# A decoder layer on eight cores: heads in pairs in phase order, bias tables from the host, casting loads, conv input beside the last pair

## The chip, the cores and the metric

One Trainium2 chip with its 8 cores, one program on all of them. The metric is the device time of the slowest core in microseconds. Core c works on half c % 2 of prompt c // 2 (1024 of 2048 positions) and on 4 of the 32 sample sequences (4 new tokens each). No core talks to another: what a second half needs of the first it computes itself.

## The reference

```python
h = rms_norm(x, norm_pre); z = h @ w_in           # 2048 -> 7680
q, k, v, g_att, c_a, c_b, g_conv = split(z)       # 12 heads x 128 each; conv parts 512 each
# attention, for (window, dilation) in ((128,1), (512,4), (2048,16)):
s = q . k[t - j*dilation] * 128**-0.5 + rel_bias[bucket(j*dilation)]   # j = 0..128, causal
o, lse = softmax(s) @ v, logsumexp(s)             # the three merged by softmax over their lse
# conv: u = c_a * sigmoid(c_b); depthwise causal conv, width 31; LayerNorm; silu; 512x512; + bias
y = concat(att * silu(g_att), c * silu(g_conv)) @ w_out
out = x + rms_norm(y, norm_post)
```

Further outputs are the new key/value cache (for the prompts k and v themselves; for the samples the old cache shifted by the 4 new rows) and the last 30 conv inputs. A sample token attends to 2048 cached rows and the new ones.

## The kernel before, in words

The program is a list `S` of steps, made in one order; each engine's program walks the same list and does its part of every step, so the order of `S` is the order on each engine. Semaphore targets are worked out while the list is made (`Sig`, `Ring`, `bank`); `fence` steps separate the stages, since tiles of different stages share addresses.

1. Setup: small loads; the bias of the samples comes from 44 small matmuls on one-hot tables (L1008), the bias of the prompts from a one-hot matmul, stored to a DRAM scratch `gscr`.
2. Normalization: 17 tiles of 128 positions (8 of the first half "c", 8 own "o", 1 sample) through a ring of four `xt` tiles; square sum on ACT, power on POOL, scaling on DVE (`hb`), 16 turns on PE (L1019), evictions to `hT` (the transposed input, 2064 columns).
3. Conv module: per block of 128 channels a pair of projections, then the 31 taps as matmuls with a diagonal `Dg` (L1040, 512 columns; L1042, samples) that DVE builds (L1369); LayerNorm over the channels by matmuls with ones (L1050, L1055) and DVE (L1387 reciprocal, L1391); the gates.
4. Twelve heads. `proj_steps` of head n is woven with `attn_steps` of head n-1. A head's projections (L989, 16 matmuls each) have channels on the partitions; weights come in halves of 512 KB from SP to `wst` (L952) and POOL casts them to a ring of three `wbf` (L1523). V is turned to time on the partitions, once for each of the 37 blocks of the three patterns (L1076); k and v are turned in f32 for the output (L1084, L1088), copied to `kst` (ring of two) and stored by ACT's queue (L1252, `kvo`). The bias table of each head is loaded with a skewed read from `gscr` (`Th`, L1217) and flipped by a matmul in f32 (L1070). Scores (L1095) read q and k with steps 1, 4 and 16; DVE adds the table (L1425, L1430), ACT exponentiates, L1108 and L1109 sum values and denominators per pattern in banks 4 to 7, and `merge` adds the patterns (L1441), divides and gates.
5. The old cache is copied DRAM to DRAM in 64 pieces of 1.5 MB from POOL's queue (`copy_some`, L1519, `kvs`), from the conv module to head 9.
6. `w_out` is loaded in 32 pieces through the two `wst` and cast by DVE and ACT to `woutb`, which takes the place of `hT`.
7. Last stage: 28 cache tiles of 128 rows (`ck`, f32, ring of two; cast on ACT, POOL and DVE), twelve key turns each (L1118), scores and values of 4 columns (L1128, L1141) in banks 2 and 3; every fourth step one output tile of 64 matmuls (L1154) in banks 4 to 7, its norm, the residual `xr`, and the store from ACT's queue.

## Time and profile before

| what | value |
|---|---|
| median of 3 runs | 2032.3 us (2016.2 to 2051.89) |
| profiled execution, slowest core (5) | span 2048.9 us; the page gives no other time of it |
| spans of the eight cores | 1966.7 to 2048.9 us |
| busy: PE, DVE, ACT, POOL | 1220.7, 614.3, 432.3, 235.6 us |
| DMA | 281.89 MB, mean 138 GB/s |

A span runs from a core's first to its last instruction. Busy times of engines overlap, so they don't add up to the span; what an engine waits for is in the chain of waits. MB count what the DMA engines moved: a copy from DRAM to DRAM is counted once there, and in the memory traffic as a read and a write.

### The profile page before, as it was taken

What the parts mean: (1) busy time and instruction counts of PE and PEld (TensorE: products, weight loads), DVE (VectorE), ACT (ScalarE), POOL (GpSimd) and SP (SyncE); (2) the same over time, 40 slices, a digit from 0 to 9 for tenths busy, and PEclk for the clock granted to TensorE, in tenths of its full rate; (3) what the DMA queues carried; (4) which work ended last, traced back from release to release, by engine and by line L of the source; (5) the groups of instructions that cost most, each with busy time, mean ns of one, the idle gap of its engine ahead of it and who ended that gap; (6) DMA issues with size and microseconds to landing.
All of it is one profiled execution on the core that took longest, in us unless ns stands there. A gap on an engine that the chain in (4) does not pass through costs nothing.

```text
span 2048.9 us, 22908 instructions; the slowest of 8 cores (1966.7 to 2048.9 us)
## 1 busy us (share of the span) xinstructions
PE 1220.7 (60%) x8406; PEld 677.4 (33%) x8406; DVE 614.3 (30%) x964; ACT 432.3 (21%) x779; POOL 235.6 (12%) x287
## 2 busy tenths in 40 slices
PE   4546875782928393929393939397692116555564
PEld 3423432331414242414242415154451113233332
DVE  1821124200232424332333232333524232222223
ACT  1810101110312121212121212131322311122121
POOL 0621100111101010101010101011000000000000
PEclk9987996886969697969696969698895557766676
DMA  4768510467686837776766666633204575376631
GB/s 122 251 168 178 136 43 1 89 131 184 142 157 134 170 130 166 149 148 148 148 159 136 146 150 153 143 93 90 70 22 133 187 198 163 110 213 172 171 143 57
DMA packets 175160, 281.89 MB, mean 138 GB/s; under 512 B 7006, under 2 KB 160222, under 8 KB 164987
## 3 DMA queue, kind: packets, MB, share of 16 engines
q1 hardware_dynamic: 139390, 151.52, 26.6%
q0 software_dynamic: 3072, 100.47, 23.4%
q10 hardware_dynamic: 32589, 28.43, 5.2%
q8 instruction: 70, 1.15, 0.2%
q14 instruction: 39, 0.32, 0.1%
HBM read 258.95 MB, written 122.13 MB: 186 GB/s over the span
## 4 chain that ended last, share of the span: by engine, by line
PE 49%; DMA 27%; DVE 10%; ACT 6%; issue 5%; ACTq 2%; POOL 1%; SPq 0%; DVEq 0%; POOLq 0%
PE bank L989 28%; DMA Th<-gscr 8%; DMA kvo<-kst 8%; PE bank L1154 7%; DMA wst<-wout 3%; DMA wst<-win 3%; DMA ck<-ckv 3%; PE bank L1040 3%; PE bank L1070 2%; ACT kbs L1284 2%; PE bank L1095 2%; PE bank L1076 1%; DVE yo L1491 1%; PE bank L1118 1%; DVE yo L1495 1%
## 5 line engine op out<-in xcount | busy, mean ns | idle before, releaser
L989 PE MATMUL bank<-hT,wbf 128*128 128x512 bf16 (+2 forms) x3776 | 646.1, 324 | 22.7 <-POOL wbf L1523 11.1
L989 PEld LDWEIGHTS bank<-hT,wbf 128*128 128x128 bf16 x3776 | 300.7, 98 | 347.0 <-issue 52.9
L1523 POOL CAST wbf<-wst 128x1024 bf16<-128x1024 f32 x120 | 124.2, 1054 | 432.4 <-PE bank L989 287.9
L1070 PE MATMUL bank<-Th,jf 128*128 128x512 f32 (+1 forms) x48 | 34.8, 880 | 207.0 <-DMA Th<-gscr 207.0
L1154 PE MATMUL bank<-woutb,mixT 128*128 128x512 bf16 (+1 forms) x576 | 144.4, 418 | 1.5 <-DVE mixT L1478 1.4
L1118 PE MATMUL bank<-identb,kbs 128*128 128x128 bf16 x336 | 44.7, 305 | 155.5 <-ACT kbs L1284 148.1
L1108 PE MATMUL bank<-Pt,Vb 128*128 128x64 bf16 (+2 forms) x456 | 70.5, 231 | 109.4 <-ACT Pt L1263 79.9
L1430 DVE SCALAR_TENSOR_TENSOR bank<-bank,Tt 128x256 f32<-128x256 f32 (+1 forms) x252 | 77.8, 361 | 174.8 <-PE bank L1095 174.4
L1070 PEld LDWEIGHTS bank<-Th,jf 128*128 128x128 f32 x48 | 14.1, 324 | 222.6 <-issue 222.6
L1154 PEld LDWEIGHTS bank<-woutb,mixT 128*128 128x128 bf16 (+1 forms) x576 | 59.7, 105 | 82.2 <-issue 26.2
L1118 PEld LDWEIGHTS bank<-identb,kbs 128*128 128x128 bf16 x336 | 31.4, 134 | 167.8 <-issue 167.8
L1402 DVE CAST kT<-bank 128x512 bf16<-128x512 f32 (+1 forms) x60 | 35.1, 586 | 161.2 <-PE bank L989 161.2
L1108 PEld LDWEIGHTS bank<-Pt,Vb 128*128 128x128 bf16 x456 | 40.8, 103 | 123.7 <-issue 119.8
L1088 PE MATMUL bank<-identf,vf 128*16 128x128 f32 x12 | 4.3, 358 | 128.2 <-DVE kst L1415 128.1
L1095 PE MATMUL bank<-qT,kT 128*128 128x64 bf16 (+2 forms) x444 | 80.5, 309 | 0.0
L1444 DVE RECIPROCAL ad<-ad 128x1024 f32<-128x1024 f32 x12 | 78.6, 6553 | 1.2
L1406 DVE COPY vf<-bank 128x512 f32<-128x512 f32 (+1 forms) x36 | 18.6, 519 | 190.1 <-ACT vT L1236 190.1
L1263 ACT ACTIVATE Pt<-bank 128x384 bf16<-128x384 f32 (+3 forms) x108 | 52.4, 485 | 102.2 <-DVE bank L1430 102.2
L1040 PE MATMUL bank<-upb,Dg 128*128 128x512 bf16 x248 | 61.3, 412 | 19.6 <-DVE Dg L1369 19.6
L1109 PE MATMUL bank<-Pt,onesb 128*128 128x64 bf16 (+2 forms) x456 | 72.3, 233 | 0.0
L1415 DVE COPY kst<-bank 128x512 f32<-128x512 f32 x24 | 16.5, 687 | 167.8 <-DMA kvo<-kst 151.4
L1462 DVE COPY kts<-bank 128x512 bf16<-128x512 bf16 x84 | 35.6, 424 | 96.2 <-PE bank L1118 96.1
(132 smaller groups left out, 1365.5 us busy)
## 6 DMA issues: line engine op xcount, KB each, us to landing
kvs<-ckv POOLq DMA_DIRECT2D x60, 1536.0 KB, 14.6
wst<-win SPq DMA_DIRECT2D x120, 512.0 KB, 6.9
ck<-ckv SPq DMA_DIRECT2D x16, 1536.0 KB, 8.8
ck<-ckv SPq DMA_DIRECT2D x48, 384.0 KB, 11.2
wst<-wout SPq DMA_DIRECT2D x32, 512.0 KB, 4.5
kvo<-kst ACTq DMA_DIRECT2D x48, 256.0 KB, 2.8
xt<-xc SPq DMA_DIRECT2D x8, 1024.0 KB, 8.7
xt<-xo SPq DMA_DIRECT2D x8, 1024.0 KB, 6.1
```

Of the source, the lines that this page charges most:

```text
L989: ins = h.matmul(bk(s.b)[:, 0:s.n], wbf[s.w.j][:, k, :], hT[:, k, s.t0:s.t0 + s.n], start=(k == 0), stop=(k == 15))
L1040: ins = h.matmul(bk(g.b), Dg[:, k, :], upb[s.i][:, g.t0 + k:g.t0 + k + 512], start=(k == 0), stop=(k == 30))
L1070: h.matmul(bk(g.b)[:, 0:g.n], jf, Th[:, g.c0:g.c0 + g.n], start=True, stop=True).then_inc(g.pe[0], 1)
L1095: ins = h.matmul(bk(s.sb)[:, c:c + n], kT[s.i][:, ks:ks + 127 * kstp + 1:kstp], qT[s.i][:, qs - 1024:qs - 1024 + (n - 1) * qst + 1:qst], s ...
L1108: h.matmul(bk(nb)[:, dd:dd + m], Vb[s.i][:, vi, :], Pt[s.pi][:, c0:c0 + m], start=(nb not in begun), stop=True, skip_group_check=True)
L1109: ins = h.matmul(bk(db)[:, dd:dd + m], onesb, Pt[s.pi][:, c0:c0 + m], start=(db not in begun), stop=True, skip_group_check=True)
L1118: ins = h.transpose(bkb(g.b)[:, 128 * hh:128 * hh + 128], kbs[:, 128 * hd:128 * hd + 128], identb)
L1154: ins = h.matmul(bk(4 + n4)[0:s.rows, :], mixT[:, c, t0:t0 + s.rows], woutb[:, c, 512 * n4:512 * n4 + 512], start=(c == 0), stop=(c == 15))
L1263: ins = h.activation(Pt[s.pi][:, c0:c0 + n], bk(s.sb)[:, c0:c0 + n], AF.Exp)
L1430: h.scalar_tensor_tensor(bk(s.sb)[:, c:c + n], bk(s.sb)[:, c:c + n], SCALE, Tt[s.i][:, s.pat, tc0:tc0 + n], ALU.mult, ALU.add).then_inc(s. ...
L1444: h.reciprocal(ad, ad).then_inc(s.rec[0], 1)
L1523: h.tensor_copy(wbf[s.j][:, 8 * s.half:8 * s.half + 8, :], wst[s.i]).then_inc(s.cast[0], 1)
```

## The change

Nearly every function is written anew. What is computed stays; this is what differs:

- **Weights.** The host lays `w_in` out in 30 units of 256 columns (two heads or two channel blocks). A unit comes as two DMAs from POOL's queue that cast to bf16 on the way (L1714) into a ring of three units. `w_out` (L1720, into the place of `hTc` and `hTo`), the pointwise weights and the cache tiles (L1735, `kbs`, `vbs`, ring of three) come by casting loads on the same queue too.
- **Bias tables.** The host makes the tables, mask included, for both kinds of half (`tb`, 12 x 128 x 960) and for the samples. SP loads one of 0.49 MB for each head (L1091).
- **Order.** The own tiles are normalized first, with 15 projections of pair 0 between the tiles (`fill`). Then come six pairs of heads: the gates of pair p and q and k of pair p+1 are woven with the attention of both heads of p; behind them stand the key turns (L1239) and V of p+1. The conv module is no stage of its own ahead of the heads: its input projections stand beside the attention of the last pair, gates, taps and LayerNorm behind it.
- **k and v.** Own positions are projected with time on the partitions (L1141, 256 columns: two heads), evicted to `st` (ring of three), stored from ACT's queue (L1418) and cast for use. Keys are then turned in bf16. V of all 16 blocks goes to a DRAM scratch (`vscr`, L1429, ACT's queue) and comes back by phase: V2 (0.79 MB, L1099) and V3 (1.05 MB, L1103) on SP's queue.
- **Attention.** q and k are evicted in phase order (position mod 4 first), so patterns are read with step 1 or 4. All three patterns add up in banks 4 to 7 (L1189, L1204, L1208), with no merge between; a bias add is one DVE instruction of up to 512 columns. Silu is tanh and a multiply, the factors 0.5 put elsewhere.
- **The cache copy** moves from POOL's to SP's queue (L1094): nine pieces for a pair, the rest at the end of the list.
- **Conv.** Diagonals in two halves, LayerNorm sums over channel blocks on DVE and ACT with one matmul each.
- **Last stage.** Output tiles go bank by bank (0 to 3), with about three cache steps (turn, score, value, in banks 4 to 7) behind each bank of 16 matmuls; residual loads and stores are on SP's queue.

The diff, cut to its core:

```diff
-    bg = [(b, r0, min(128, 2044 - r0)) for b in range(4) for r0 in range(0, 2044, 128)]
...
+    units = []
+    for p in range(6):
+        units += [("q", p, p), ("k", p, 6 + p), ("v", p, 12 + p), ("g", p, 18 + p)]
+    units += [("cb", 0, 26), ("ca", 0, 24), ("cb", 1, 27), ("ca", 1, 25), ("cg", 0, 28), ("cg", 1, 29)]
+    wring = Ring(3)
...
+    def V_steps(p):
+        return [VO(p, 0), VO(p, 1), VO(p, 2), BW(p, 2), VO(p, 3), VC(p, 3), BW(p, 3), VC(p, 2), VC(p, 1), BW(p, 1),
+                VC(p, 0, True), BW(p, 0)]
...
+    for p in range(6):
+        A, after_A = attention(p)
+        F = [G_(2 * p, 0), G_(2 * p, 1), G_(2 * p + 1, 0), G_(2 * p + 1, 1), GS(p)]
+        n = p + 1
+        if p < 5:
+            F += [Q(2 * n, 0), Q(2 * n, 1), KC(2 * n, 0), KC(2 * n, 1), KO(n, 0), KO(n, 1), KO(n, 2), KO(n, 3),
+                  Q(2 * n + 1, 0), Q(2 * n + 1, 1), QS(n), KC(2 * n + 1, 0), KC(2 * n + 1, 1)]
+            weave(F, A)
+            copy_some(4)
+            weave([KT(2 * n), KT(2 * n + 1), KVS(n, True), KS(n)] + V_steps(n), after_A)
+            flush()
+            copy_some(5)
+        else:
...
+            F += conv_in()
+            weave(F, A)
+            copy_some(4)
+            later = after_A
...
+    weave(M[:n_out], [])
+    weave(M[n_out:], CS)
+    for n4 in range(4):
+        out_bank(8, n4)()
+    copy_some(len(bg))
...
+            elif s.kind == "w":
+                e.wait_all(s.need)
+                for q in range(2):
+                    h.dma_start(out=wbf[s.j][:, 8 * q:8 * q + 8, :],
+                                in_=win_d[s.u, :, 2048 * q:2048 * q + 2048].rearrange("p (k c) -> p k c", k=8)).then_inc(s.ready[q][0], 16)
```

How the instructions move, at three places. First PE at the start of head 2's projections before (Th is the skewed bias table, vf the f32 values for the store):

```order
L1084 MATMUL bank<-identf,vf 128x128 x4
L1088 MATMUL bank<-identf,vf 16x128
L1070 MATMUL bank<-Th,jf 128x512
L1070 MATMUL bank<-Th,jf 128x256
L1095 MATMUL bank<-qT_101,kT_103 128x128
L1095 MATMUL bank<-qT_101,kT_103 128x256
L989 MATMUL bank<-hT,wbf_63 128x512 x16
L1095 MATMUL bank<-qT_101,kT_103 128x256 x2
L989 MATMUL bank<-hT,wbf_63 128x512 x16
L1108 MATMUL bank<-Pt_119,Vb_107 128x128
L1109 MATMUL bank<-Pt_119,onesb 128x128
```

and after, in the first head's attention of pair 0, where the second pattern begins (V_86 is V2, L1165 its scores, hTo the own half of the input):

```order
L1165 MATMUL bank<-qT_71,kTp_74 128x128
L1189 MATMUL bank<-Pt_91,Vn 128x2x32
L1189 MATMUL bank<-Pt_91,onesb 128x2x32
L1189 MATMUL bank<-Pt_91,Vn 128x2x32
L1189 MATMUL bank<-Pt_91,onesb 128x2x32
L1144 MATMUL bank<-hTo,wbf_68 128x16 x32
L1165 MATMUL bank<-qT_71,kTp_74 128x128
L1165 MATMUL bank<-qT_71,kTp_74 128x256
L1165 MATMUL bank<-qT_71,kTp_74 128x128
L1189 MATMUL bank<-Pt_92,V_86 128x128
L1189 MATMUL bank<-Pt_92,onesb 128x128
L1189 MATMUL bank<-Pt_92,V_86 128x256
```

The table's turn and the f32 turns are gone; the first instruction with V_86 is the one that needs V back from DRAM.

Second, the copies. Before, the last of them stand on POOL between the weight casts of the heads:

```order
L1523 CAST wbf_62<-wst_60 128x1024
L1519 DMA kvs<-ckv 32x12288 x2
L1532 COPY sgs_all<-sg_104 128x16
L1519 DMA kvs<-ckv 32x12288
L1535 CAST vs_new<-ksm 16x128
L1523 CAST wbf_63<-wst_59 128x1024
L1523 CAST wbf_63<-wst_60 128x1024
L1519 DMA kvs<-ckv 32x12288
L1526 COPY qs_all<-qT_101 128x16
L1523 CAST wbf_61<-wst_59 128x1024
L1523 CAST wbf_61<-wst_60 128x1024
L1519 DMA kvs<-ckv 32x11904
```

After, the end of SP's program (yo is the output tile, xr the residual):

```order
L1125 DMA y<-yo_140 128x2048
L1121 DMA xr_137<-xs 16x2048
L1125 DMA y<-yo_141 128x2048
L1125 DMA ys<-yo_140 16x2048
L1094 DMA kvs<-ckv 32x12288 x14
L1094 DMA kvs<-ckv 32x11904
```

The last 15 of the 64 copies moved behind the store of the last output tile; the program's end waits for them.

Third, PE in the last stage before, around one output tile:

```order
L1118 MATMUL bank<-identb,kbs 128x128 x12
L1128 MATMUL bank<-qs_all,kts_129 128x4 x12
L1141 MATMUL bank<-pts_131,vbs_127 128x4 x12
L1146 MATMUL bank<-pts_131,onesb 128x48
L1154 MATMUL bank<-woutb,mixT 128x512 x64
L1118 MATMUL bank<-identb,kbs 128x128 x12
L1128 MATMUL bank<-qs_all,kts_128 128x4 x12
L1141 MATMUL bank<-pts_132,vbs_126 128x4 x12
L1146 MATMUL bank<-pts_132,onesb 128x48
```

and after (hTc and hTo hold w_out there):

```order
L1321 MATMUL bank<-pts_61,vbs_134 128x4 x12
L1326 MATMUL bank<-pts_61,onesb 128x48
L1296 MATMUL bank<-identb,kbs_130 128x128 x12
L1306 MATMUL bank<-qs_all,kts_135 128x4 x12
L1334 MATMUL bank<-hTc,mixT 128x512 x8
L1334 MATMUL bank<-hTo,mixT 128x512 x8
L1321 MATMUL bank<-pts_60,vbs_132 128x4 x12
L1326 MATMUL bank<-pts_60,onesb 128x48
L1296 MATMUL bank<-identb,kbs_131 128x128 x12
L1306 MATMUL bank<-qs_all,kts_136 128x4 x12
L1334 MATMUL bank<-hTc,mixT 128x512 x8
```

An output tile was 64 matmuls in one piece between groups of cache tiles; now 16 of them stand between single cache steps, the score of a tile (L1306) right behind its turn (L1296).

## Rows read from the trace of the kernel before

**Rows 1.** The page, its head and the busy time of each engine
```profile
span 2048.9 us, 22908 instructions; the slowest of 8 cores (1966.7 to 2048.9 us)
...
PE 1220.7 (60%) x8406; PEld 677.4 (33%) x8406; DVE 614.3 (30%) x964; ACT 432.3 (21%) x779; POOL 235.6 (12%) x287
```

**Rows 2.** Busy by stage: us, PE, PEld, DVE, ACT, POOL, clock, DMA share, GB/s
```profile
0.00:33.00 33.00, 20.91 (x94) 19.45 (x94) 3.28 (x15) 0.00 (x0) 1.09 (x10) 1.00 0.15 32
33.00:114.00 81.00, 30.64 (x272) 26.71 (x272) 52.56 (x69) 52.81 (x69) 39.56 (x17) 1.00 0.69 230
114.00:182.00 68.00, 36.45 (x261) 17.61 (x261) 5.36 (x14) 3.21 (x9) 13.25 (x15) 0.84 0.82 189
182.00:306.00 124.00, 98.02 (x643) 46.52 (x643) 22.70 (x19) 10.31 (x23) 15.13 (x16) 0.87 0.47 108
306.00:366.00 60.00, 30.09 (x67) 12.60 (x68) 25.18 (x29) 12.51 (x17) 0.00 (x0) 0.67 0.01 2
366.00:404.00 38.00, 35.74 (x223) 16.14 (x221) 6.71 (x11) 4.92 (x11) 7.14 (x8) 0.98 0.53 111
404.00:1556.00 1152.00, 739.27 (x5027) 408.90 (x5027) 362.03 (x555) 251.01 (x484) 127.06 (x195) 0.83 0.59 133
1556.00:1640.00 84.00, 14.98 (x109) 10.26 (x109) 23.54 (x46) 23.15 (x34) 0.00 (x0) 0.50 0.58 185
1640.00:2049.00 409.00, 214.63 (x1712) 119.16 (x1712) 112.95 (x208) 74.39 (x133) 32.39 (x28) 0.68 0.52 153
```

**Rows 3.** The page, the chain that ended last, by line
```profile
PE bank L989 28%; DMA Th<-gscr 8%; DMA kvo<-kst 8%; PE bank L1154 7%; DMA wst<-wout 3%; DMA wst<-win 3%; DMA ck<-ckv 3%; PE bank L1040 3%; PE bank L1070 2%; ACT kbs L1284 2%; PE bank L1095 2%; PE bank L1076 1%; DVE yo L1491 1%; PE bank L1118 1%; DVE yo L1495 1%
```

**Rows 4.** The same chain in order of time: start us, us, what
```profile
681.71 17.08 DMA kvo<-kst
701.67 15.84 DMA Th<-gscr
...
1462.39 2.98 DMA kvo<-kst
1468.22 7.16 DMA Th<-gscr
```

**Rows 5.** Busy time over a middle and a late head, columns as in rows 2
```profile
1100.00:1199.00 99.00, 62.20 (x428) 34.49 (x428) 32.27 (x50) 21.62 (x42) 11.49 (x19) 0.83 0.65 153
1380.00:1460.00 80.00, 65.25 (x449) 37.51 (x448) 33.61 (x52) 22.40 (x43) 9.05 (x13) 0.89 0.25 71
```

**Rows 6.** Timeline of PE in a late head: start us, us, line, operation
```profile
1380.83 1.15 PE L1095 MATMUL bank<-qT,kT 128*128 128x64 bf16 x8
...
1424.10 0.55 PE L989 MATMUL bank<-hT,wbf 128*128 128x16 bf16 x16
...
1426.35 10.52 PE L989 MATMUL bank<-hT,wbf 128*128 128x512 bf16 x48
```

**Rows 7.** DMA queues, 404 to 1340 us: packets, MB, share of 16 engines
```profile
q0 software_dynamic: 2624, 85.55, 43.2%
q1 hardware_dynamic: 79024, 39.84, 17.2%
```

**Rows 8.** DMA queues, 36 to 86 us, the loads of x
```profile
q1 hardware_dynamic: 1809, 13.22, 80.1%
```

**Rows 9.** DMA queues, 1650 to 2045 us, the last stage
```profile
q1 hardware_dynamic: 5792, 52.56, 47.2%
```

**Rows 10.** The output tensor kvo, from issue to landing
```profile
DMA to landing us min/median/max: 2.3/2.8/20.4
```

**Rows 11.** Groups of instructions of the conv module, shapes kept apart
```profile
L1040 PE MATMUL bank<-upb,Dg 128*128 128x512 bf16 x248 | 61.3, 412 | 19.6 <-DVE Dg L1369 19.6
...
L1391 DVE TENSOR_TENSOR sq<-cf,mean 128x1040 f32<-128x1040 f32 x4 | 5.0, 1242 | 5.7 <-ACT cact L1208 5.6
...
L1387 DVE RECIPROCAL rstd<-rstd 128x512 f32<-128x512 f32 x2 | 6.7, 3353 | 2.9 <-ACT rstd L1205 2.9
```

**Rows 12.** The page, memory traffic
```profile
HBM read 258.95 MB, written 122.13 MB: 186 GB/s over the span
```

More of the change, by code:

```diff
@@ L427, in x3 @@
-        s.xT = g.pe
+        s = X[ti]
+        t = add("x3", ti=ti, x=s, b=4 + 2 * (ti % 2))
+        t.pe = [pe_x.next() for _ in range(2)]
+        s.pe = t.pe[1]
+        t.ev = (a_hT.next(), v_hT.next())
+        t.need = [bank(t.b + q, t.ev[q]) for q in range(2)]
+        x_ev[ti] = t.ev
+    D = {hd: Step("head", hd=hd, i=hd % 3, vos={}, vcs={}) for hd in range(12)}
+    kq_free = [()] * 3
+    sg_free = [()] * 2
+    st_ring = Ring(3)
+    stores = []
+    Kb_free = ()
+    ksb_free = ()
@@ new lines, in GS, with f, staged @@
+    def GS(p):
+        def f():
+            nonlocal sgt_free
+            w = U["g", p]
+            s = project("gs", "o", [(16 * x, 16, w, 128 * x, 1024) for x in range(2)], [w], sgt_free, p=p)
+            s.th = a_th.next()
+            s.out = v_g.next()
+            s.need = bank(s.b, s.out)
+            sgt_free = (s.out,)
+            flush()
+            done_with([w])
+        return f
+    def staged(s, after):
+        s.i, s.sneed = st_ring.next()
+        s.out = a_st.next()
+        s.need = bank(s.b, s.out)
+        s.after = after
+        s.cast = v_cast.next()
+        flush()
+        def f():
+            t = add("store", s=s)
+            t.done = [d_st[s.i].next() for _ in range(2 if s.use == "kvs" else 1)][-1]
+            st_ring.freed[s.i] = (s.cast, t.done)
+        stores.append(f)
@@ L435, in build @@
             x3(it - 2)
[L437 to L451 removed]
+            for f in fill.get(it - 2, ()):
+                f()
@@ L1121, in pe_program @@
                 b = s.b
[L1122 to L1124 removed]
+                e.wait_all(new_end)
+                if s.ct < 7:
+                    e.wait_all(s.c.kt)
                 e.wait_all(s.need)
```

2376 lines of the change are left out of this document (1236 added, 1140 removed).

## The prediction

> **What bounds the kernel now.** I first read the span and the busy sums [rows 1]: 2048.9 us on the slowest core and PE busy for 60% of it. No time of the profiled execution beside its span is given; the median of the three runs, 2032.3 us, is 0.8% below it, so the sum is made against the span and the median is taken 0.8% lower. Busy time by stage [rows 2] shows where PE is not busy: normalization 81 us (PE 31), the conv module to 404 us, the twelve heads 1152 us (PE 739), the load of w_out 84 us (PE 15), cache attention with the output 409 us (PE 215). The clock column says the same: 0.50, the 1.2 GHz level, where PE waits for w_out, and 0.83 and 0.68, mixtures of the two levels, in the heads and in the last stage. The chain of waits [rows 3] names what PE waits for: besides projections, 8% each for the bias table's load (Th<-gscr) and the key/value store (kvo<-kst). In order of time [rows 4] a head in the middle pays 17.08 + 15.84 us for these two, a late one 2.98 + 7.16. The difference is traffic: a head takes 99 us while the cache is copied (DMA share 0.65) and 80 us when the copies are over (0.25) [rows 5]. So the heads are bound by PE work plus two exposed transfers that the background copy makes longer.
>
> **Prices.** At 2.4 GHz, 48 matmuls of 512 columns take 10.52 us, so a projection of 16 takes 3.5 us, and 16 of 16 columns 0.55 us [rows 6]. Transfers: the copy DRAM to DRAM moves 85.55 MB in 936 us at a share of 43.2%, that is 85.55/(0.432 x 936) = 211 GB/s if it had the engines to itself; the weight and store rows beside it 247 GB/s [rows 7]. Loads with 8 KB rows: 13.22/(0.801 x 50) = 330 GB/s [rows 8]. Cache and residual loads in the last stage: 52.56/(0.472 x 395) = 282 GB/s [rows 9].
>
> **The change, part by part.**
> Removed from PE: the turn of the bias table (48 matmuls), the V turns by position class, the f32 turns for the store, and with them both exposed waits. Keys and values now come out of the projection with time on the partitions and are stored as they are. What is late next is the V path through DRAM.
> 1. Normalization. x (16.8 MB) and four weight units (8.4 MB) at 330 GB/s: 76 us, plus 8 us to the first tile and 8 us for the last tile's chain: 92 us, against 114 now [rows 2]. Fifteen projections (52 us) lie beside it. Not less, since these bytes must come; if the ring of four x tiles limits as before (81 us for 17), the same.
> 2. Rest of pair 0: seven projections and the 16-row one, 8 x 3.5 = 28 us.
> 3. A pair on PE: 24 x 3.5 = 84; 64 small matmuls 2.2; the 16-row keys and values 3.5; key turns 1; attention of two heads 2 x 15,360 columns at 3.5 us per 8,192 = 13, plus 2 for matmuls with a stride (eight of 64 columns, stride 16, take 1.15 us now [rows 6] against 0.22 by columns): 106 us. A pair on DMA: nine copies of 1.573 MB at 211 GB/s 67 us; 8.4 MB of weights at 330 GB/s 25 us; stores, V write and read back, tables, 6 MB at 247 GB/s 24 us: 116 us. By another way, two middle heads use 2 x 99 x 0.65 = 129 us of full share for 30 MB [rows 5]; 28.5 MB are 121 of it. PE and DMA are near each other, and neither hides the other fully. What is exposed: V comes back (V2) behind four copies on SP's queue, and the stores have three buffers, while a store lands in up to 20.4 us [rows 10]. Bounds for a pair: 106 (nothing exposed) to 106 + 40 (a V and a store wait of 20 us each). I take 125 for pairs 1 to 4 (116 + 9) and 114 for pair 0, whose first half has no copies: 614 us. The heads now take 1152.
> 4. Last pair with the conv input: gates 4 x 3.5, conv 16 x 3.5, small ones 10, attention 15: 95, with 7 of waits 102 us. Then the conv gate, 8 x 3.5 + 2 = 30 us, with w_out's first half loading beside it.
> 5. Taps: 248 matmuls at 0.219 = 54, 124 small ones 4, start 4: 62 us; the diagonal is built in halves, so the 19.6 us wait [rows 11] is covered by the other half's taps.
> 6. LayerNorm and pointwise: per 512 positions on DVE 3 x 0.69 + 3.35 (reciprocal) + 2 x 2.45 (four channel blocks at 1.24 per 1040) + 4 x 0.69 = 13, with the waits for ACT 17; two chunks, a small one and the pointwise part: 45 us [rows 11].
> 7. Output and cache attention. The load of w_out is gone from the path (84 us). PE: 32 x 3.5 = 112; 28 tiles at 1.5 = 42; about 20 times 1.5 us where the scores stand right behind the turn and wait for the evictions: 184 us. DMA: 25 tiles of 1.573 MB, residual and store 16.8 MB, together 56 MB at 282 GB/s: 199 us. I take 205, and 20 for the 16-row tile.
> 8. A tail that was not there. Of the 64 copies, 49 stand inside the pairs; 15 now stand on SP's queue behind the last store. Nothing runs beside them: 23.6 MB at 211 GB/s = 111 us, with the completion 114. Bounds: 71 us at the 330 GB/s of loads, 160 us if two cores that copy at once get a third less. I stay at the copy's own row.
>
> Sum: 92 + 28 + 614 + 102 + 30 + 62 + 45 + 205 + 20 + 114 = 1312 us of span, and 0.8% less is 1302; I forecast 1305 us.
>
> Costed at nothing: the weight casts leave POOL, which PE did not wait for in the heads (they ran ahead by three weight tiles, and still do by three units; without that cover a unit costs its 25/4 = 6 us each time). The norm's power stays on POOL, now in line with cache loads that wait for a free tile; two output buffers cover a tile period of about 6 us, and without them each of eight tiles would pay up to that. The residual load and the store are now both on SP, in turn, with no copy between them.
>
> One rule bears on terms 3 and 8. The trace has 258.95 MB read and 122.13 written, 186 GB/s of memory traffic [rows 12]; a copy counts there twice, so a pair in the new order has about 43 MB and the tail 47 MB. The Trainium skill (HBM Reference, Specifications (TRN2)) gives a core about 358 GB/s when both cores of a pair stream. By it a pair would take 119 us, as by the sum, but the tail 132 us instead of 111, and the total 1333. No stretch of the trace reaches that traffic for long, so it neither confirms nor denies it.
>
> **Rivals.**
> A. The casting loads are slow. All weight, cache and w_out tiles (124 MB) now come through POOL's queue with a cast, which no row of before shows. At 200 GB/s of source bytes a pair's weights take 42 instead of 25 us (+17, five times 85) and the last stage 196 + 60 = 256 (+51): about 1450 us. For it: POOL's queue is the only one and weight units, w_out and cache tiles stand in line. Against: rows are long (4 to 8 KB). The Trainium skill (DMA: Bandwidth & Descriptors, SWDGE vs HWDGE vs iDMA) adds a mechanism, the descriptors are written by GpSimd into SBUF, where VectorE can lock it out; no run here shows it.
> B. DMA does not bind. Pairs fall to PE's 108 us (-74), the last stage to 184 (-21), the tail to 71 (-43): 1175 us. For it: late heads, without copies, lose only the table and store waits. Against: two middle heads use 129 us of full share (3), and a pair moves nearly as much.
> C. Slower than before: the cast queue starves PE outright. Pairs need 8.4 MB, the last pair and gate 15, the last stage 39 MB, w_out's half 8. It decides from about 62 GB/s: a pair 8.4/0.062 = 135 us (+10, four times, +21 for pair 0), last pair and gate 14.7/0.062 = 237 (+105), last stage (39.3 + 8.4)/0.062 = 769 (+564): 2042 us; below that it is slower, at 55 GB/s about 2260. For it is only that the path is unseen. Against: copies on this same queue run at 211 GB/s.
> D. The order doesn't overlap as it says: V back from DRAM, stores and the score chain cost each pair the 40 us bound: 1312 + 5 x 21 = 1417 us. I count it with A, as the time is alike.
>
> **How the numbers follow.** Forecast 0.52, A and D 0.25, B 0.18, C 0.03, anything near the old time 0.02. The likeliest case's own range is 1250 to 1380. For 8 in 10 it must hold most of A, D and half of B: 1205 to 1470 us. Faster by over 2% (about what a measurement of this kernel can tell) 0.96, same 0.01, slower 0.03.
>
> **What would show it.** DMA share near 0.9 in the pairs with a period of 114 to 127 us and PE's clock above 0.9; PE waits for V2 and for st of a few us each; DMA share near full and some 200 us in the output stage; at the end over 100 us in which only kvs<-ckv runs. Periods near 145 us with PE waiting for wbf would be A; near 108, B. The forecast is wrong if the tail is under 70 us, or if the normalization with its projections takes over 120.

## The result

The changed kernel takes 1571.0 us (median of 5 runs), 0.7745 of the kernel before [0.7712, 0.7779]. The forecast was 1305 us, range 1205 to 1470: faster, as said, but 266 us less so, and outside the range. Every ratio is to the kernel before, timed on the same chip. (Runs in which one die was disturbed by a lower clock are left out of every ratio; where fewer than three others remain, their times are given one by one.)

The page of the changed kernel, its head, busy time and memory traffic, against [rows 1, 12], and its chain by line, against [rows 3]:

```profile
span 1564.1 us, 21693 instructions; the slowest of 8 cores (1526.3 to 1564.1 us)
...
PE 1061.2 (68%) x8688; PEld 678.0 (43%) x8688; DVE 457.8 (29%) x619; ACT 353.9 (23%) x639; POOL 74.6 (5%) x143
...
HBM read 270.82 MB, written 128.36 MB: 255 GB/s over the span
...
PE bank L1144 17%; PE bank L1141 12%; DMA kvs<-st 8%; PE bank L1334 7%; DMA kvo<-st 6%; PE bank L1268 4%; DMA kbs<-ckv 3%; DMA xt<-xo 2%; PE bank L1189 2%; DMA vscr<-Vn 1%; DMA V<-vscr 1%; DVE ad L1601 1%; DVE hb L1551 1%; ACT junk L1395 1%
```

PE has 160 us less to do and the turn and load of the bias table are gone, as the change says; memory traffic per second rose from 186 to 255 GB/s. The two transfers that lead the chain of waits now are both stores (kvs<-st, the 16 new rows, and kvo<-st), 14% of it together; before, the store kvo<-kst had 8%.

Busy time by stage on the slowest core, columns as in [rows 2]: last part of the normalization; rest of pair 0's own projections; pairs 1 to 3 (each taken from 15 us after its first gate projection); last pair; conv gate; taps; LayerNorm and pointwise; output and cache; 16-row tile; tail.

```profile
30.00:112.00 82.00, 58.64 (x518) 41.93 (x519) 44.13 (x49) 50.97 (x69) 1.07 (x2) 0.96 0.75 204
112.00:162.00 50.00, 48.14 (x389) 35.00 (x387) 10.07 (x15) 12.80 (x22) 2.11 (x4) 1.00 0.49 107
...
306.00:460.00 154.00, 111.69 (x927) 78.61 (x925) 44.14 (x53) 31.76 (x59) 4.21 (x8) 0.88 0.82 159
460.00:606.00 146.00, 110.37 (x917) 77.68 (x916) 44.24 (x53) 31.52 (x58) 4.22 (x8) 0.89 0.83 165
606.00:746.00 140.00, 113.58 (x925) 79.20 (x924) 44.31 (x53) 31.92 (x58) 4.21 (x8) 0.90 0.82 171
...
870.00:1023.00 153.00, 99.11 (x859) 56.94 (x858) 35.54 (x62) 22.52 (x50) 8.20 (x14) 0.82 0.85 168
1023.00:1056.00 33.00, 29.73 (x196) 14.39 (x193) 17.07 (x20) 6.16 (x14) 0.76 (x1) 1.00 0.21 47
1056.00:1118.00 62.00, 59.37 (x374) 28.10 (x375) 24.42 (x23) 10.66 (x22) 6.04 (x10) 0.95 0.55 107
1118.00:1176.00 58.00, 18.20 (x71) 7.02 (x70) 35.22 (x47) 26.46 (x37) 0.00 (x0) 0.62 0.14 55
1176.00:1421.00 245.00, 175.52 (x1623) 95.72 (x1623) 60.09 (x124) 55.66 (x124) 31.57 (x58) 0.88 0.69 137
1421.00:1445.00 24.00, 16.73 (x77) 6.55 (x77) 6.13 (x10) 2.82 (x9) 0.54 (x1) 0.86 0.21 44
1445.00:1564.00 119.00, 0.00 (x0) 0.00 (x0) 0.00 (x0) 0.00 (x0) 0.00 (x0) 0.50 0.97 199
```

The tail is there at the forecast length, and the conv gate and taps are as forecast. Too long are the pairs, the last pair, the output stage and the start, and by 13 us the LayerNorm stage. The chain in order of time shows where a pair's time goes (one pair, 291 to 443 us):

```profile
332.33 3.51 PE bank L1141 x32
336.05 29.21 DMA kvo<-st
366.38 1.75 DVE ad L1601
...
390.18 5.29 PE bank L1141 x32
398.20 28.89 DMA kvs<-st
427.91 15.12 PE bank L1141 x123
```

Twice in a pair a store holds everything up for almost 30 us. The timeline of ACT at the second of them (start, us, line, operation, and in brackets the idle time before it with its releaser) shows how a store reaches PE: the eviction of a value projection finds its buffer `st` taken by the store of the 16 new rows, and PE finds its bank not evicted.

```profile
404.65 0.60 ACT L1366 ACTIVATE st<-bank 128x512 f32<-128x512 f32 x1 [2.90 <-PE bank L1141]
404.72 0.37 ACTq L1418 DMA_DIRECT2D kvo<-st  x1
427.17 0.60 ACT L1366 ACTIVATE st<-bank 128x512 f32<-128x512 f32 x1 [21.92 <-DMA kvs<-st]
```

PE's longest waits over the whole span, in us, times and the longest:

```profile
PE bank L1141 <- ACT st L1366: 63.3, 5, 19.0
PE bank L1255 <- DMA ccr<-cconv: 49.3, 1, 49.3
PE bank L1144 <- ACT st L1366: 48.0, 4, 17.7
PE bank L1231 <- DVE hb L1551: 40.0, 13, 14.3
PE bank L1306 <- DVE kts L1662: 38.9, 15, 5.2
PE bank L1288 <- DVE s L1634: 32.0, 2, 16.8
```

`st` is the ring of three buffers for the stores, `ccr` the old conv rows, `kts` the turned cache keys. The experiments take the first three, the fifth and the first loads; the LayerNorm (s) was left as it is. All are edits of the changed kernel (1571 us, ratio 0.7745).

### The profile page after: what moved, and what is told of

It is laid out like the page before. It is cut to its first block, busy times and chain, and to the rows that moved or that the text cites. A ratio compares the mean times of both kernels' runs of the same rounds, so it can differ in the third digit from the quotient of the medians.

```text
span 1564.1 us, 21693 instructions; the slowest of 8 cores (1526.3 to 1564.1 us)
## 1 busy us (share of the span) xinstructions
PE 1061.2 (68%) x8688; PEld 678.0 (43%) x8688; DVE 457.8 (29%) x619; ACT 353.9 (23%) x639; POOL 74.6 (5%) x143
## 4 chain that ended last, share of the span: by engine, by line
PE 48%; DMA 22%; DVE 8%; issue 6%; ACT 5%; another core or an unknown queue 3%; ACTq 0%; POOL 0%; DVEq 0%; SPq 0%; POOLq 0%
PE bank L1144 17%; PE bank L1141 12%; DMA kvs<-st 8%; PE bank L1334 7%; DMA kvo<-st 6%; PE bank L1268 4%; DMA kbs<-ckv 3%; DMA xt<-xo 2%; PE bank L1189 2%; DMA vscr<-Vn 1%; DMA V<-vscr 1%; DVE ad L1601 1%; DVE hb L1551 1%; ACT junk L1395 1%
## 5 line engine op out<-in xcount | busy, mean ns | idle before, releaser
L1144 PE MATMUL bank<-hTo,wbf 128*128 128x512 bf16 (+1 forms) x1728 | 288.9, 318 | 48.8 <-ACT st L1366 48.0
L1141 PE MATMUL bank<-wbf,hTo 128*128 128x256 bf16 (+1 forms) x1728 | 205.3, 281 | 20.9 <-ACT kTn L1423 20.7
L1144 PEld LDWEIGHTS bank<-hTo,wbf 128*128 128x128 bf16 x1728 | 130.4, 99 | 181.2 <-issue 66.4
L1141 PEld LDWEIGHTS bank<-wbf,hTo 128*128 128x128 bf16 (+1 forms) x1728 | 170.1, 99 | 48.6 <-issue 22.3
L1141 PE MATMUL bank<-wbf,hTc 128*128 128x256 bf16 x768 | 93.8, 289 | 63.3 <-ACT st L1366 63.3
L1589 DVE SCALAR_TENSOR_TENSOR bank<-bank,Tt 128x512 f32<-128x512 f32 (+2 forms) x132 | 84.4, 648 | 117.6 <-PE bank L1168 69.3
L1141 PEld LDWEIGHTS bank<-wbf,hTc 128*128 128x128 bf16 x768 | 79.2, 104 | 77.6 <-issue 64.6
L1144 PE MATMUL bank<-hTc,wbf 128*128 128x512 bf16 x384 | 87.8, 383 | 0.0
L1334 PE MATMUL bank<-hTc,mixT 128*128 128x512 bf16 (+1 forms) x288 | 86.5, 455 | 1.4 <-DVE mixT L1679 1.4
L1601 DVE RECIPROCAL ad<-ad 128x256 f32<-128x256 f32 x48 | 83.0, 1739 | 0.0
L1714 POOL DMA_DIRECT2D wbf<-win x60 | 31.9, 539 | 970.0 <-PE bank L1144 577.5
L1189 PE MATMUL bank<-Pt,onesb 128*128 128x128 bf16 (+1 forms) x360 | 56.0, 225 | 0.0
```

Source lines behind the costliest of these rows:

```text
L1141: ins = h.matmul(bk(s.b)[0:n, dst:dst + 256], src[:, k, t0:t0 + n], wbf[w.j][:, k, :], start=(k == 0), stop=(k == 15), skip_group_check=many)
L1144: ins = h.matmul(bk(s.b)[:, dst:dst + n], wbf[w.j][:, k, coff:coff + 128], src[:, k, t0:t0 + n], start=(k == 0), stop=(k == 15), skip_grou ...
L1189: ins_ = h.matmul(part(bk(b)), lhs, mov, start=(b not in begun), stop=True, skip_group_check=True)
L1334: ins = h.matmul(bk(s.b)[0:s.rows, :], mixT[:, c, t0:t0 + s.rows], wo[c // 8][:, c % 8, 512 * s.n4:512 * s.n4 + 512], start=(c == 0), stop ...
L1589: h.scalar_tensor_tensor(v, v, SCALE, t, ALU.mult, ALU.add).then_inc(s.bias[0], 1)
L1601: h.reciprocal(v, v).then_inc(s.out[0], 1)
```

## The experiments

### Taking the copies away, or the tail, or single waits

**no_copy.** `bg = []`: the 64 background copies are left out.

> Leaves out the copy of the old cache rows into the output (64 transfers, all but the four new rows of each sequence). Theory 2, the copies hold up the stores and so PE: pairs 1 to 4 fall from 145 us to 110 to 118, the last pair loses its 49 us wait, the tail of 119 us goes: 1564 - 4 x 30 - 49 - 119 = about 1275 us. Rival, the waits for the store buffers come from the order of the queues alone (one ACT queue, three buffers): pairs stay at 135 or more, and the time is about 1370. The output stage (245 us) has no copies beside it and stays in both.

Measured 1268.7 us, ratio 0.6227 [0.6165, 0.6289]: 302 us less, as theory 2 had it. Pairs 1 to 4 take 114 to 118 us and ACT has no wait for a store among its longest. One pair, columns as above:

```profile
288.00:404.00 116.00, 108.50 (x920) 77.97 (x926) 44.33 (x53) 31.91 (x58) 4.23 (x8) 0.97 0.37 91
```

On the profiled cores the difference is 21 us in pair 0, 115 in pairs 1 to 4, 49 in the last pair and 119 in the tail. The start and the output stage (264 us with the 16-row tile, against 262) did not change: copies have no part in those two misses.

**tail_moved.** The last `copy_some(len(bg))` stands ahead of the taps instead of at the end.

> The 15 copies that ran alone behind the last store (119 us in the trace of the changed kernel) now stand on SP's queue ahead of the conv taps. Theory 1, the tail is a matter of place: the taps and the LayerNorm stage take 120 us at a DMA share of 0.55 and 0.14, so most of the copies find free engines there; the tail goes and the later stages grow by 0 to 25 us: 1455 to 1480 us against 1571. Rival, the traffic is only moved: w_out's second half and the first cache tiles land later behind the copies, and the output stage pays it: 1500 us or more. If tail and stage were bound by memory traffic as a whole, about 1540.

Measured 1513.4 us, 0.7441 [0.7389, 0.7493], near the rival. The tail of 119 us is gone, but the conv gate and its wait for the sample bias tables (`lmt`, behind the copies on SP's queue, 28 us of the chain) take 21 us more, and the output stage waits 26.8 us for w_out's second half and is 32 us longer. Half of what was moved came back.

**ccr_first.**

```diff
             flush()
-            copy_some(5)
+            copy_some(5 if p < 4 else 0)
...
-            copy_some(4)
+            copy_some(9)
             later = after_A
```

> The five copies issued at the end of pair 4 are issued behind the last pair's steps instead, so that the cache rows of the conv (ccr, 30 partitions) are no longer behind them on SP's queue. Theory 3: PE's wait of 49 us for ccr goes: 1520 to 1530 us. Rival: the wait is for the buffer or for a busy memory and comes back at the next ccr load or the conv gate: 1555 to 1575.

Measured 1570.5 us, 0.770 [0.764, 0.776]: theory 3 missed. PE no longer waits for ccr, but as long for something else:

```profile
PE bank L1144 <- DVE sgc L1528: 50.2, 1, 50.2
```

DVE stands there in the add of `tsamp`, whose loads were now the first behind nine copies on SP's queue. So the wait is neither ccr's nor its buffer's: whichever load is next behind the block pays.

**sp_order.** The nine copies come behind both loads (`copy_some(9)` after the step tsamp).

> The five copies at the end of pair 4 and the four of the last pair are issued behind the loads of the conv rows (ccr) and of the sample bias tables (tsamp, lmt); the tail keeps its 15. Theory 3b, formed after ccr_first, where the 49 us wait came back as a wait of DVE for lmt: SP's queue is served in order, and whatever load stands behind a block of copies pays for it. With both loads ahead the wait goes and the nine copies run beside the taps: 1505 to 1530 us. Rival: w_out's second half and the first cache tiles then land late, and the output stage gives it back: 1555 or more.

Measured 1521.8 us, 0.7535 [0.7404, 0.7665]: 49 us less, theory 3b held. Here the copies beside gate and taps cost little: from the gate to the first output tile 155 us, against 150.

**kvs_buf.** The 16 rows get a buffer `sk` of their own, outside the ring of three.

> The 16 rows of new keys and values get a staging buffer of their own and no longer take one of the three of the stores (two evictions instead of one). Theory 4, one slow store in the ring stops PE: the second stall of each pair (17 to 31 us, released by kvs<-st in the chain of waits) goes, five times about 20 us: 1460 to 1490 us. Rival, DMA binds and another wait takes its place (next kvo store, V2): 1545 to 1575.

Not faster: 1604 us, pairs of 156, 150, 147 and 147 us, so theory 4 fell. The wait for the 16 rows is gone, and ACT's waits for the other stores rose from 80.0 to 177.1 us, as much as went. From the last output matmul to the end it took 134 us against 125, and each stage before a few us more; why is open. That it is slower is not shown either: in another run four of its cores took 1522 to 1558 us, as the changed kernel's do (1516 to 1569).

### Is it how the copies stand, or how many?

**spread.** One copy behind every three or four steps, held by a wait on the projection counter.

```diff
+                e.wait_all(s.after)      # after=(pe_proj.now(),)
                 h.dma_start(out=kvs_d[b, r0:r0 + nr, :], in_=ckv_d[b, 4 + r0:4 + r0 + nr, :]).then_inc(s.done[0], 16)
...
-            weave(F, A)
-            copy_some(4)
+            weave(spaced(F, 4), A)
```

> The nine copies of a pair no longer stand in two blocks of four and five behind the pair's steps: one is issued every three or four projections, each held by a wait on the projection counter. Same bytes. Theory 5, the blocks do the harm (a store of 256 KB must get past up to five transfers of 1.57 MB in flight, and PE stops in between; afterwards the engines are idle): pairs 1 to 4 fall from 145 us to 120 to 130, and the wait for ccr in the last pair to under 15 us: 1430 to 1480 us against 1571. Rival, the engines' time is what counts (nine copies of 7.5 us and the rest of a pair do not fit in less): pairs stay at 140 or more, 1540 to 1575. The pair without copies takes 115 us, with a DMA share of about 0.4; 67 us of copies just fill what is free there.

Measured 1569.6 us, 0.777 [0.764, 0.790]: pairs 1 to 4 of 144, 139, 142 and 145 us. Theory 5 fell: with nine copies in a pair, how they are grouped is not the fault.

**copy_6k.** The copy takes half the columns of 256 rows: `kvs_d[b, r0:r0 + nr, 1536 * x:1536 * x + 1536]`.

> The same 64 copies of 1.57 MB at the same places, but each takes one half of the columns (keys or values) of 256 rows, so that its pieces are 6 KB with gaps between them; in the trace of the changed kernel a copy goes in packets of 48 KB that hold a DMA engine for 3.5 us each, and a store has 16 packets of 1 KB on every engine. Theory 8, small packets stand behind large ones on the same engine: with packets of 6 KB (about 0.45 us) a store lands in under 10 us, ACT's waits for kvo<-st and kvs<-st (170 us in all) fall below 60, and pairs 1 to 4 take 120 to 130 us instead of 145; with the last pair's wait shorter too: 1440 to 1490 us against 1571. Rival (DMA time is what binds, as spread seemed to say): pairs stay at 140 or more, 1550 to 1580. A third case: copies in small packets are slower, the tail grows over 130 us and eats the gain.

Measured 1628.5 us, 0.797 [0.791, 0.803]. The longest wait of ACT for a store fell from 24.4 to 13.7 us, but the 14 such waits still add up to 166.9 us (170.5 in the changed kernel), and pairs 1 to 4 took 142 to 146 us. Theory 8 fell too. Of the loss, about 30 us lie ahead of the taps (PE waits 60.1 us for ccr, against 49.3, and 18.1 for DVE's `sgc`) and about 30 in the tail, the third case of the expectation; why the tail is longer with small packets was not settled.

**st_spaced.** The projections that need a store buffer are dealt out between the others.

```diff
-        return [VO(p, 0), VO(p, 1), VO(p, 2), BW(p, 2), VO(p, 3), VC(p, 3), BW(p, 3), VC(p, 2), VC(p, 1), BW(p, 1),
-                VC(p, 0, True), BW(p, 0)]
+        return [VO(p, 0), VC(p, 3), VO(p, 1), VC(p, 2), VO(p, 2), BW(p, 2), VC(p, 1), VO(p, 3), VC(p, 0, True), BW(p, 3), BW(p, 1),
+                BW(p, 0)]
...
-            F += [Q(2 * n, 0), Q(2 * n, 1), KC(2 * n, 0), KC(2 * n, 1), KO(n, 0), KO(n, 1), KO(n, 2), KO(n, 3),
-                  Q(2 * n + 1, 0), Q(2 * n + 1, 1), QS(n), KC(2 * n + 1, 0), KC(2 * n + 1, 1)]
+            F += [Q(2 * n, 0), KC(2 * n, 0), KO(n, 0), Q(2 * n, 1), KC(2 * n, 1), KO(n, 1), Q(2 * n + 1, 0), Q(2 * n + 1, 1),
+                  KO(n, 2), QS(n), KC(2 * n + 1, 0), KC(2 * n + 1, 1), KO(n, 3)]
```

> Same copies, same bytes; the four key and the four value projections that need a store buffer no longer stand in a row but two or three other projections apart (the write of V to DRAM comes about three steps later). Theory 9, three buffers and four stores in a row are the fault: with 7 to 10 us between them most stores have landed, and the two stalls of a pair (12 to 19 us each on PE) shrink by half or more: pairs 125 to 132, 1500 to 1520 us. Rival: the stores land no sooner, the stalls only move, and V comes back later: 1560 to 1600.

Measured 1647.0 us, 0.808 [0.800, 0.816]. Pairs take 150 to 158 us; PE now waits for the cast of the 16 rows, whose eviction waits for a buffer that a key store holds:

```profile
PE bank L1245 <- DVE vs_new L1506: 104.7, 6, 26.8
```

Four experiments had changed which transfer was late, and none had made the pair shorter by more than 3 us. So the next ones changed amounts.

**no_store.** The stores of new keys and values are left out.

> Leaves out the stores of the new keys and values (kvo and the new rows of kvs); a store buffer is free when it is cast. The copies stay. The traffic of a pair falls by about 1 MB, 5 to 10 us of the engines' time. Theory 10, PE is tied to the copies through the three store buffers: pairs 1 to 4 fall from 145 us to 122 or less. Rival, the pair is bound by the engines' time whatever waits show it (so far the sum of the waits stayed when kvs_buf, spread and copy_6k changed which store was late): V's way through DRAM or the weights become late instead and pairs take 135 us or more.

Measured 1539.8 us. Pairs 1 to 4 take 135, 114, 139 and 114 us, 125.5 in the mean, between the two expectations, and now PE waits for V's way through DRAM. Three of them:

```profile
290.00:425.00 135.00, 113.93 (x932) 80.02 (x931) 44.33 (x53) 31.93 (x59) 4.21 (x8) 0.91 0.97 175
425.00:539.00 114.00, 106.60 (x931) 77.03 (x928) 44.23 (x53) 32.10 (x59) 4.22 (x8) 1.00 1.00 173
539.00:678.00 139.00, 112.05 (x921) 79.17 (x919) 44.35 (x53) 31.51 (x58) 4.21 (x8) 0.90 0.99 179
```

The DMA share is 0.97 to 1.00. With PE's tie to the stores cut, a pair takes as long as its transfers do, about 125 us. The stores are worth the rest, some 19 us: in part by their own bytes (48 stores of 256 KB, 2.1 MB a pair), in part by the wait for their buffers.

**copies_5** and **copies_13.** Two and three, or six and seven copies in a pair instead of four and five.

> Five copies in each of pairs 0 to 4 (two and three) instead of nine; the other 20 join the tail. The pair without copies took 115 us, with nine 145. If the cost is even (3.3 us per copy: each holds up the stores behind it), pairs take 131 us; if it is a matter of filling the engines (free time 69 us, 9 copies 67), five copies cost little: 115 to 121 us. The tail has 35 copies at 7.9 us, 277 us, so the whole is about 1650 or 1600.

> Thirteen copies in each of pairs 0 to 4 (six and seven), so none is left for the last pair and the tail. Even cost of 3.3 us per copy: pairs 1 to 4 158 us, last pair unchanged or longer by the wait for ccr, no tail: 1490 to 1515 us. If the engines are full at nine, each further copy costs its 7.5 us: pairs 175 us, 1560 to 1600.

Measured 1648.6 us (one run), and 1648.9 us (0.808 [0.803, 0.813]). The first is the time of the expectation's other case, by luck: its pairs are as short as the case of 1600 us had them, but from the last output matmul to the end, with 35 copies, it took 337 us, 9.6 for each copy where the expectation had 7.9. Pairs 1 to 4 with five copies take 119, 118, 115 and 114 us, no more than without any; with thirteen 193, 184, 185 and 180 us. One pair of each:

```profile
287.00:406.00 119.00, 110.02 (x926) 78.19 (x925) 44.11 (x53) 31.72 (x58) 4.23 (x8) 0.97 0.76 156
```

```profile
517.00:702.00 185.00, 112.03 (x932) 78.80 (x931) 44.13 (x53) 31.71 (x59) 4.22 (x8) 0.83 0.88 167
```

So it is not an even hold-up: five copies, in blocks of two and three, are free, and from nine to thirteen each costs (185 - 145)/4 = 10 us. That is more than the 7.5 us of my row, and dearer than full engines allow: the DMA share is 0.88, not 1.

### What a copy costs

In the tail of the changed kernel core 2 copies from 1445 to 1564 us, and its neighbour core 3 is done at 1535. Core 2 while both copy, and after; then core 3 in the first of these stretches (last three numbers: clock, DMA share, GB/s of copied bytes):

```profile
1460.00:1520.00 60.00, 0.00 (x0) 0.00 (x0) 0.00 (x0) 0.00 (x0) 0.00 (x0) 0.50 0.95 157
1540.00:1560.00 20.00, 0.00 (x0) 0.00 (x0) 0.00 (x0) 0.00 (x0) 0.00 (x0) 0.50 0.97 313
...
1460.00:1520.00 60.00, 0.00 (x0) 0.00 (x0) 0.00 (x0) 0.00 (x0) 0.00 (x0) 0.50 1.02 168
```

The same transfers go at 157 and at 313 GB/s at the same "busy share". So the share counts time in which an engine waits for something that the neighbour also uses. sp_order's tail shows that it is the neighbour alone. There core 4 stops at 1449 us and core 1 at 1480, each counted from its own start. Core 5 has its double rate from 1450 us, while core 0 goes on at the single one and gets the double one only from 1480 (core 5, then core 0 twice):

```profile
1450.00:1460.00 10.00, 0.00 (x0) 0.00 (x0) 0.00 (x0) 0.00 (x0) 0.00 (x0) 0.50 0.97 315
...
1450.00:1460.00 10.00, 0.00 (x0) 0.00 (x0) 0.00 (x0) 0.00 (x0) 0.00 (x0) 0.50 1.04 167
1480.00:1490.00 10.00, 0.00 (x0) 0.00 (x0) 0.00 (x0) 0.00 (x0) 0.00 (x0) 0.50 0.97 315
```

Cores 2 and 3, and 6 and 7, do the same at 1460 us. copy_only puts a number to what two neighbours share.

**copy_only.** All steps but the 64 copies are left out (`S[:] = [s for s in S if s.kind == "copy"]`).

> Leaves out everything but the 64 copies of cache rows (100.5 MB a core) on SP's queue, all eight cores at once. In the tail of the changed kernel a packet of 48 KB takes 4.7 us while both cores of a pair (0 and 1, 2 and 3, ...) copy and 2.4 us while the neighbour does something else. Theory 11, the two cores of a pair share one memory bandwidth of about 660 GB/s in which a copied byte counts twice, 165 GB/s of copying for each: 600 to 625 us. Rival 1, a copy has its rate of 211 GB/s by itself, as my sum had it: 475 to 490 us. Rival 2, the engines are the limit (2.4 us per packet): 305 to 320 us.

Measured 614.7 us: theory 11, and neither rival. The page:

```profile
span 612.9 us, 116 instructions; the slowest of 8 cores (610.6 to 612.9 us)
...
DMA packets 3072, 100.47 MB, mean 164 GB/s; under 512 B 1024, under 2 KB 1024, under 8 KB 1024
...
HBM read 100.47 MB, written 100.47 MB: 328 GB/s over the span
```

328 GB/s of traffic per core with all cores at it, and a copy is read and written: 164 GB/s of copying, 1.573/0.164 = 9.6 us for one. (The 330 GB/s that the prediction had for plain loads [rows 8] is near this, but was bytes divided by share; the window itself moved 13.22 MB in 50 us, 264 GB/s.) The Trainium skill (HBM Reference, Specifications (TRN2)) has the two cores of a memory domain share its bandwidth, with about 358 GB/s for each when both stream; the runs agree in kind and show 328.

A pair by this account: nine copies 28.3 MB of traffic, weights 8.4, stores, V and tables 6, together 42.7 MB, or 130 us at 328 GB/s. With five copies 30.1 MB, 92 us, hidden behind PE's 115. With thirteen 55.3 MB, 169 us. Measured 145, 117 and 185. Without the stores it is 40.6 MB or 124 us, measured 125.5. So where the stores are there and the memory is full, a pair takes some 15 us more than its traffic, and without them hardly any: as far as this sum goes, that is the price of PE's tie to the stores.

The account does not hold for a block of copies by itself. Pair 0 of the changed kernel has only four copies, 27 MB or 82 us, and still took 21 us more than without them. The four are issued together at 225 us, and the chain has behind them

```profile
241.40 31.37 DMA kvs<-st
```

With six copies (copies_13) pair 0 took 152 us, where its 33 MB are 101. What stands right behind a block waits for the block, though the pair as a whole has room.

### The output stage and the start

**score_later.**

```diff
-            CS.append(cscore(*nx))
         CS.append(cvalue(*x))
+        if nx:
+            CS.append(cscore(*nx))
```

> In cache attention the scores of the next tile are issued behind the values of this one instead of right behind the next tile's key turns, so PE does other work while ACT and DVE evict the turned keys. Theory 6: PE waits 38.9 us there (15 times, for DVE, which stands in the norm of an output tile, behind GpSimd's power) and 8 us for ACT; about 35 of them go: 1530 to 1540 us. Rival: the stage is bound by the cache tiles' loads (17 us of waits for kbs now), which then grow: 1560 to 1571.

Median 1557.5 us, 0.769 [0.754, 0.784], an interval too wide for 14 us by itself; the profiled stage, from the first to the last output matmul, is 242 us instead of 262. PE's wait for DVE's eviction fell from 38.9 to 13.7 us, but 17.2 us for the exponentials (`pts`) came up:

```profile
PE bank L1321 <- ACT pts L1473: 17.2, 11, 5.0
...
PE bank L1306 <- DVE kts L1662: 13.7, 8, 4.8
```

**w_later.** The second and third weight unit wait for x tiles 1 and 3.

> The second and third weight unit are loaded when x tiles 1 and 3 have landed, instead of at the start. Theory 7: the first x tile lands at 24.8 us because it shares the engines with three weight units (6.3 MB of source); with two of them later it lands at about 12 us and the start gains 8 to 13 us: 1558 to 1563 us. Rival: the same bytes are only moved inside the stage, and the weights are then late for the first projections: 1566 to 1575.

Two runs, 1572 and 1575 us, 0.778 [0.754, 0.803]: nothing gained, theory 7 missed. It rested on a misreading: the transfer that lands at 24.8 us in the changed kernel is the third x tile. The first lands at 12.3 us there, and the rest follow about 6 us apart. With w_later they come no sooner (ACT at the first and the third tile: start, us):

```profile
15.75 1.91 ACT L1397 ACTIVATE junk<-xt 128x2048 bf16<-128x2048 f32 x1
...
26.75 1.91 ACT L1397 ACTIVATE junk<-xt 128x2048 bf16<-128x2048 f32 x1 [4.04 <-DMA xt<-xo]
```

### Putting it together

**all1** is copy_6k, sp_order and score_later; **best** is sp_order, score_later and the tail's copies two by two in the output stage.

> copy_6k, sp_order and score_later together. If the three act on different waits, their gains add: sp_order gave 49 us, score_later 14, copy_6k by theory 8 80 to 130 (part of it the same 49 us): 1390 to 1440 us. If theory 8 falls, 1500 to 1510.

> sp_order and score_later, and the 15 copies of the tail issued two by two behind the stores of the eight output tiles. The output stage has a DMA share of 0.69 over 245 us, so 76 us are free for copies that take 112 alone. If they fill what is free: stage 285 us, no tail but the last two or three copies: 1430 to 1450 us. Rival, as with tail_moved about half comes back (cache tiles and residual loads late): 1460 to 1480. If nothing is gained over sp_order with score_later: 1507.

Measured 1526.3 us (0.747 [0.742, 0.753]) and 1502.8 us (0.737 [0.731, 0.743]). all1 came out near the case in which theory 8 falls, plus what small packets cost. best missed the expectation that copies fill idle engines: its output stage grew from 242 to 346 us and PE waits 96.2 us for cache tiles. By the traffic account this had to be: 56 MB of tiles and rows and 47 MB of copies are 103 MB, 314 us at 328 GB/s.

**balanced.** Copies dealt out by that account, with the scores as in score_later (those lines are not shown here).

```diff
+    copy_some(6)                                   # ahead of pair 0
+                copy_some(1)                       # behind each load of conv rows
-            copy_some(4)
+            copy_some(3)
-            copy_some(5)
+            copy_some(4 if p < 4 else 0)
+    copy_some(11)                                  # behind the bias tables' load
+                copy_some(1)                       # at each output tile
```

> The copies are dealt out by the memory traffic of each stage (a core's share taken as 330 GB/s, a copy as 3.15 MB): 6 ahead of pair 0, 3 and 4 in each of pairs 0 to 3, 3 in pair 4, 4 in the last pair behind the loads of the conv rows, 11 behind the bias tables' load, one at each output tile, 3 left at the end; and the scores as in score_later. Theory 11: below the share a copy costs nothing, as in copies_5, so the pairs take 115 to 122 us, the last pair about 100, the output stage under 300: 1300 to 1360 us. Rival, the free share is not to be had in practice (tail_moved and best got back only half and a third): 1420 to 1460.

Measured 1418.8 us (1416.9 to 1421.9), 0.702 [0.695, 0.709]: 152 us less than the changed kernel, faster than both, but at the edge of the rival's 1420 to 1460 and not in the 1300 to 1360 of theory 11. The page has 281 GB/s of traffic over the span. On the slowest core pair 0 takes about 155 us (nine of its 13 copies are issued within it, six of them in one block), pairs 1 to 4 125 to 132, not 115 to 122: seven copies are 36.4 MB, 111 us at 328 GB/s, which by the account fits beside PE's 115 and in practice costs 10 to 15 us.

**balanced2** issues five copies in the normalization and two ahead of pair 0, in place of the six there, and takes one out of each of pairs 0 to 3.

> As balanced, but five of the six copies ahead of pair 0 are issued right behind the last x tile of the normalization (its DMA share there was 0.5), two ahead of pair 0, six instead of seven in pairs 0 to 3, twelve behind the bias tables' load, five left at the end. By theory 11 pair 0 falls from 150 to 120 to 130 us and pairs 1 to 3 from 127 to 119 to 124; the normalization grows by at most 10, the tail by 15: 1375 to 1400 us. Rival: pair 0 was long because V2, V3 and the tables stand behind copies on SP's queue, and five copies ahead of them hold them up as much: 1410 to 1430.

Two runs, 1424 and 1445 us, 0.707 [0.695, 0.720]: no gain. Pair 0 fell from 150 to 124 us (core 0), but the gates of pair 0 start at 185 instead of 158 us. What pair 0 gained, the normalization lost.

## Why the prediction was wrong, by its own steps

By the stages above, the sum of 1312 us stands against a span of 1564:

| term | forecast | measured |
|---|---|---|
| 1, 2: normalization, rest of pair 0 | 92 + 28 | 162 |
| 3: pair 0 | 114 | 129 |
| 3: pairs 1 to 4 | 500 | 579 |
| 4: last pair with conv input | 102 | 153 |
| 4, 5: conv gate, taps | 30, 62 | 33, 62 |
| 6: LayerNorm, pointwise | 45 | 58 |
| 7: output and cache, 16-row tile | 205, 20 | 245, 24 |
| 8: tail | 114 | 119 |

**What was right.** What the change removes from PE, the end of the wait for the bias table, the tail and its place, and the order of PE's work. The casting loads are not what is slow (rival A): PE has no wait for `wbf` in the changed kernel, and 17.1 us for the cache tiles in the whole output stage. The prediction also counted the old wait for the store of k and v as removed; that one stayed, as the stores' 14% of the chain show.

**Pairs, the step that failed: "211 GB/s if it had the engines to itself".** I divided bytes by busy share [rows 7] and treated the share as work that adds up. It depends on what the neighbour does: 157 or 313 GB/s at the same share of 0.95 to 0.97. The quantity that adds up over a whole pair is traffic, in which a copy counts twice. It gives 130 us a pair instead of 116, and 9.6 us for one copy beyond the limit instead of 7.5. The prediction did have this count, from the Trainium skill's figure, and set it aside because 119 us agreed with 116; at the measured 328 GB/s the same count gives 130.

**Pairs, the second term: 9 us for what is exposed.** I had named the stores and V's return and bounded them at 40; I took 9. The measured pair is 15 us above its traffic; no_store, without the stores, is 2 us above its own. So the tie through three buffers is worth about 13 of the 19 us between the two, and the rest is the stores' own 2.1 MB. That is rival D's mechanism, with stores rather than V. D's pair of 146 us (106 and its bound of 40) is the measured 145, but by a wrong division: it had 116 for the transfers where 130 were needed. Its total, 1417 us, was still 154 short, as the other stages were over too.

**Pair 0: 114, measured 129.** It was taken as free of copies in its first half; the four in its second half cost it about 20 us, as said above (the stage in the table starts a few us behind its first gate).

**Last pair: 7 us of waits, measured 49.** I listed the copies' queue for V2 and for the residual loads and not for the conv rows: five copies stood ahead of them. At 9.6 us each they are 48 us. ccr_first and sp_order show it; with three copies ahead (copies_5) the wait is 31.8 us, with seven (copies_13) 61.5.

**Output stage: 205, measured 245.** The sum took the larger of DMA (199) and PE (184). By traffic the 56 MB are 171 us, so memory does not bind this stage. PE waited 38.9 us behind evictions, as DVE has the norm of an output tile ahead of them, and 17 us for cache tiles. score_later gives back 20 us of the stage; the rest is open between PE's order and the three cache buffers. LayerNorm and pointwise (45, measured 58) were not taken apart.

**Start: 120, measured 162.** The last x tile is turned at 119.5 us, not at 92, and eleven projections are still to do then, where I counted eight. The first tile is there at 12.3 us and not after 8, and the own tiles land about 6 us apart until 54 us. From 60 us on ACT takes a tile every 4 to 9 us, in line with the evictions of the projections woven in. That this coupling sets the pace of the second half is read from the chain only; no experiment changed it.

**The tail: 114, measured 119, by the wrong price.** Core 2 ran most of it at 157 GB/s and the end, after core 3 was done, at 313. Its mean of 199, near the 211 of my row, comes from that mixture, so the close hit is luck. Had both ended together, 47 MB would take 144 us.

**The range** ended at 1470 because its upper cases were alternatives. Four terms (start, pairs, last pair, output) were each 40 to 95 us over, and no case added them.

## What to carry to other kernels

Count a stage's memory traffic, a DRAM-to-DRAM copy twice, and divide by what one core gets while its neighbour streams too (328 GB/s here); compare with PE's time in that stage. Here copies well below that line were free (five in a pair, in blocks of two and three), seven near it cost 10 to 15 us, and above it each cost its full 9.6 us; none of the regroupings of copies, stores or packets tried here changed that. Apply the count to stretches as short as a block of copies too: four in one block cost 21 us in a pair that had room for them. What is due soon must not stand on a queue behind a block of copies: find each such load, not only the one that shows, for the wait moves to the next.

## What the runs showed of the hardware

- Two neighbouring cores share a memory bandwidth: all eight copying, each has 164 GB/s of copied bytes (328 of traffic); a core whose neighbour has stopped has 313 to 315, and in sp_order each core's rate doubles when its own neighbour stops and not when others do.
- The DMA busy share doesn't tell how much more fits: 0.95 at 157 GB/s and 0.97 at 313 GB/s for the same kind of copy in the same kernel.
- Two neighbouring cores run unevenly: in the changed kernel cores 0 and 1 took 1526 and 1556 us, 2 and 3 1564 and 1535, 4 and 5 1534 and 1561, 6 and 7 1530 and 1561. With five copies in a pair, below the limit, the pairs' periods agree on all cores within 4 us.
- The copies go in packets of 48 KB and a store in pieces of 1 KB; pieces of 6 KB for the copies shortened the longest wait for a store from 24.4 to 13.7 us and left the sum of the waits.
